# Carrying the queries through the key weights as fp32 matmuls on unsplit operands, with other loads in the first stage

## The chip, the cores and the metric

One Trainium2 chip, 8 cores, one launch. Each core computes 64 of the 512 tokens (every eighth), reads all weights itself, and no core waits for another. The metric is the time of the slowest core in device microseconds; the time before is 817.59 us, the median of three runs (814.31 to 818.98).

## The reference, cut to what matters

One decoder layer on x (512 x 2048), float32. Three head groups share one projection of h = RMSNorm(x): A (6 heads, dilated windows), B (4 heads, two softmax maps of 64 dimensions each, difference weighted by lambda) and C (6 heads, stick-breaking). Their outputs go through w_out, then an MLP with squared relu (w_mlp_in, w_mlp_out) and a final RMSNorm.

```python
h = rmsnorm(x, g_attn[l])
proj = h @ w_in[l]
...
logits = jnp.einsum('bihpd,bshpd->bphis', qi, k).astype(jnp.float32) * scale + bias   # B
...
z = jnp.einsum('bihd,bshd->bhis', qi, k).astype(jnp.float32) * scale                  # C
...
x = x + mixed @ w_out[l]
h = rmsnorm(x, g_mlp[l])
x = x + jnp.square(jax.nn.relu(h @ w_mlp_in[l])) @ w_mlp_out[l]
```

## The kernel before, in words

**No keys for A and C.** The scores q k^T are q (x W_k)^T = (q W_k^T) x^T. For A and C the kernel never makes keys: it carries each query of the core through the key weights into the space of x (the array `carried_ring`) and multiplies that by x transposed. B's keys are made for all 512 tokens, since its heads are narrow.

**Split operands.** TensorE reads most operands as fp32r, and accuracy is kept by splitting a value v into hi (v rounded by the write to fp32r) and lo = v - hi. ACT makes hi (L536; L533 for x, which is scaled by g) and DVE lo (L844; L840 for x). Loads come in units of 1 MB, split in two halves of 1024 columns; `split_order` (L86) is the one order of the halves that ACT, DVE, SP and TensorE all follow. A product of two split operands is three matmuls (`three`, L1181); where hi and lo of the queries stand side by side as 128 columns, it is two. True fp32 matmuls are used in small places: the turns of outputs by `halves` (L1406, 8 heads of 64 columns), the bias rows, the sums of squares.

**Stages.** (1) `first_phase` (L74): B's keys (`b_keys`, L1198) and all queries of the core (`project_q`, L1191), 48 halves; GpSimd squares x (L499, L502). At its end the query rows are scaled, split and turned (`turn_q`, L1209, between the last three b_keys), and B's keys are copied in two parts (L572, L889). (2) The carry stage: 48 items (`carry`, L1238: 8 matmuls of 128 columns each), 16 steps of two `add_scores` (L1257: 12 matmuls each), between them B's scores (L1284), transposes, softmax, C's sums. An item's way is: TensorE to bank; ACT copies the part of the lo queries (L586) and makes hi (L590); GpSimd subtracts (L507); DVE adds the bank and writes lo (L903). Three banks are in turn. (3) The weighing: x is weighted by the probabilities (`weigh`, L1372) and projected by wv (L1392). (4) w_out, the MLP, the final norm.

**Queues.** SP issues all unit loads in order (L433-L454), each after the slot it takes has been split: `slot_free` (L424) waits for the lo of the slot's last unit, and for the squares of x. There are 7 slots, and 4 more that open later in `work`; one of these waits for the stored bias rows (L437). Behind unit 9 stand x_own and eleven small loads (L457-L466). The bias values come from two matmuls of the table with one-hot columns, just ahead of the first carry; ACT copies them at item 2 (L628), stores them to DRAM (L631), and at item 6 loads them back skewed, two DMAs of 896 KB (L639). DVE needs them for the first logits (L908, item 15).

```python
        for i in range(4):
            cols = slice(P * (4 * (m % 2) + i), P * (4 * (m % 2) + i) + P)
            q = q_ac[:, (6 if m < ITEMS // 2 else 0) + (4 * (m % 3) + i) % 6, :, :]
            o = bank[4 + m % 3][:, P * i:P * i + P]
            for t in range(2):
                last = mm(o, w[:, t, cols], q.rearrange("p t q -> p (t q)"), t == 0)
```

## Time and profile before

| what | value |
|---|---|
| median of three runs | 817.59 us |
| profiled execution, slowest core (5): span | 819.1 us |
| nearest of the runs shown to that span | 818.98 us |
| spans of the eight cores | 795.4 to 819.1 us |
| busy: TensorE, its weight loads, DVE, ACT, GpSimd | 695.8, 538.5, 637.7, 550.0, 99.5 us |
| read from HBM | 226.53 MB, 277 GB/s over the span |
| granted TensorE clock, cores 0 to 3 and 4 to 7 (median) | 0.952 and 0.914 |

The span runs from the first to the last instruction of a core; for the profiled execution no time besides it is given, and the nearest run is 0.1 us away from it. Busy time of TensorE counts a matmul until its modelled end, so matmuls overlap, and its pace is read better from the distance of starts. The granted clock is a share of 2.4 GHz, averaged over a stretch: 0.5 is the lower level, 1.2 GHz.

### The profile page before, as it was taken

How to read it: one execution, taken by the hardware profiler on the slowest of the kernel's cores; microseconds unless marked ns; L12 is line 12 of the kernel's file. 1: busy time of each engine (PE TensorE's matmuls, PEld its weight loads, DVE VectorE, ACT ScalarE, POOL GpSimd, SP SyncE). 2: the span in 40 equal slices, each digit the busy share in tenths (PEclk: the TensorE clock that was granted, in tenths of full speed). 3: DMA queues.
4: the chain of work that ended last, by engine and by line, in shares of the span. 5: the costliest groups of instructions: out<-in, count | busy, mean ns of one | idle time of the engine just before them, and what ended most of it. 6: DMA issues, size and time to landing. Idle time of an engine off the chain costs nothing.

```text
span 819.1 us, 9203 instructions; the slowest of 8 cores (795.4 to 819.1 us)
## 1 busy us (share of the span) xinstructions
PE 695.8 (85%) x3282; PEld 538.5 (66%) x3282; DVE 637.7 (78%) x709; ACT 550.0 (67%) x748; POOL 99.5 (12%) x92
## 2 busy tenths in 40 slices
PE   2869999999999889998888899987877877778775
PEld 2646779999999879897556666654444544445442
DVE  3968976448755688887988899987887877777776
ACT  2737546557955577676776799877776777676674
POOL 7426612222422000000000000000000000000000
PEclk9987887668876999999996999999999999999998
DMA  8987893947552577678898999999999999999992
GB/s 255 332 265 266 269 305 114 272 118 238 167 154 103 194 257 278 238 267 272 278 333 304 327 342 342 344 323 345 345 345 327 344 343 345 327 340 341 344 348 69
DMA packets 33889, 227.71 MB, mean 278 GB/s; under 512 B 4932, under 2 KB 4932, under 8 KB 6772
## 3 DMA queue, kind: packets, MB, share of 16 engines
q1 hardware_dynamic: 32888, 225.24, 81.6%
q10 hardware_dynamic: 956, 1.89, 1.3%
q8 instruction: 26, 0.43, 0.2%
q14 instruction: 19, 0.16, 0.1%
HBM read 226.53 MB, written 0.58 MB: 277 GB/s over the span
## 4 chain that ended last, share of the span: by engine, by line
PE 40%; DMA 35%; DVE 16%; ACT 5%; issue 3%; SPq 1%; ACTq 0%; POOLq 0%; POOL 0%; DVEq 0%
PE bank L1169 39%; DMA work<-w_down 19%; DMA work<-w_up 11%; DVE w_parts L844 10%; DMA raw<-wq 4%; ACT w_parts L536 3%; DMA raw<-wkb 1%; DVE x_parts L844 1%; DVE x_parts L840 1%; ACT x_parts L536 1%; DVE probs_hi L844 0%; DVE work L1113 0%; SPq L451 0%; DVE carried_ring L1052 0%; DVE hidden L1123 0%
## 5 line engine op out<-in xcount | busy, mean ns | idle before, releaser
L844 DVE TENSOR_TENSOR w_parts<-raw,w_parts 128x1024 fp32r<-128x1024 f32 x258 | 318.0, 1267 | 60.8 <-ACT w_parts L536 60.4
L536 ACT ACTIVATE w_parts<-raw 128x1024 fp32r<-128x1024 f32 x258 | 262.5, 1054 | 97.7 <-DMA raw<-w_down 28.7
L1169 PE MATMUL bank<-w_parts,own_stationary 128*128 128x512 f32 x768 | 229.6, 437 | 56.5 <-DVE w_parts L844 55.4
L1169 PEld LDWEIGHTS bank<-w_parts,own_stationary 128*128 128x128 f32 x768 | 142.6, 202 | 138.9 <-DVE w_parts L844 113.8
L1169 PE MATMUL bank<-w_parts,hidden 128*128 128x512 f32 x512 | 147.7, 421 | 31.7 <-DVE w_parts L844 28.5
L844 DVE TENSOR_TENSOR w_parts<-work,w_parts 128x1024 fp32r<-128x1024 f32 x118 | 139.9, 1219 | 21.7 <-ACT w_parts L536 21.3
L1169 PEld LDWEIGHTS bank<-w_parts,hidden 128*128 128x128 f32 x512 | 88.3, 190 | 85.4 <-DVE w_parts L844 71.1
L536 ACT ACTIVATE w_parts<-work 128x1024 fp32r<-128x1024 f32 x118 | 120.3, 1053 | 34.4 <-DMA work<-w_down 16.5
L1169 PE MATMUL bank<-carried_ring,x_parts 128*128 128x384 f32 (+3 forms) x384 | 72.3, 352 | 0.0
L1169 PEld LDWEIGHTS bank<-carried_ring,x_parts 128*128 128x128 f32 x384 | 70.4, 247 | 0.0
L1169 PE MATMUL bank<-probs_hi,x_parts 128*128 128x512 f32 (+3 forms) x256 | 62.8, 318 | 3.8 <-DVE x_parts L844 3.8
L1169 PE MATMUL bank<-q_of_a_and_c,w_parts 128*128 128x128 f32 x384 | 65.7, 332 | 0.0
L1169 PEld LDWEIGHTS bank<-q_of_a_and_c,w_parts 128*128 128x128 f32 x384 | 62.0, 250 | 1.0 <-issue 1.0
L903 DVE TENSOR_TENSOR carried_ring<-bank,work 128x256 fp32r<-128x256 f32 x48 | 20.2, 421 | 48.0 <-POOL work L507 48.0
L507 POOL TENSOR_TENSOR work<-work,carried_ring 128x256 f32<-128x256 f32 x48 | 41.0, 855 | 121.7 <-ACT carried_ring L590 121.7
L586 ACT ACTIVATE work<-bank 128x256 f32<-128x256 f32 x48 | 18.8, 392 | 48.8 <-PE bank L1169 48.8
L840 DVE SCALAR_TENSOR_TENSOR x_parts<-raw,small,x_parts 128x512 fp32r<-128x512 f32 x48 | 41.6, 906 | 12.8 <-ACT x_parts L533 12.8
L1169 PEld LDWEIGHTS bank<-probs_hi,x_parts 128*128 128x128 f32 x256 | 45.5, 188 | 7.1 <-DVE x_parts L844 4.3
L725 ACT ACTIVATE carried_ring<-bank,small 128x512 fp32r<-128x512 f32 x32 | 22.1, 692 | 28.7 <-PE bank L1169 28.6
L1169 PE MATMUL bank<-probs_lo,x_parts 128*128 128x512 f32 (+3 forms) x128 | 41.3, 322 | 0.0
L1169 PE MATMUL bank<-x_parts,probs_hi 128*128 128x512 f32 x96 | 26.4, 438 | 14.7 <-DVE probs_hi L844 14.7
L533 ACT ACTIVATE x_parts<-raw,small 128x512 fp32r<-128x512 f32 x48 | 32.1, 724 | 8.6 <-DMA raw<-x_t 8.6
(171 smaller groups left out, 628.5 us busy)
## 6 DMA issues: line engine op xcount, KB each, us to landing
raw<-w_up SPq DMA_DIRECT2D x41, 1024.0 KB, 30.0
raw<-w_down SPq DMA_DIRECT2D x41, 1024.0 KB, 29.9
work<-w_up SPq DMA_DIRECT2D x23, 1024.0 KB, 29.9
work<-w_down SPq DMA_DIRECT2D x23, 1024.0 KB, 30.0
raw<-wq SPq DMA_DIRECT2D x16, 1024.0 KB, 16.8
raw<-wv SPq DMA_DIRECT2D x12, 1024.0 KB, 5.8
raw<-x_t SPq DMA_DIRECT2D x11, 1024.0 KB, 12.6
raw<-wkac SPq DMA_DIRECT2D x10, 1024.0 KB, 12.3
```

The source lines that it names most:

```text
L507: nc.gpsimd.tensor_tensor(from_lo[:, m % 3, :], from_lo[:, m % 3, :], carried[:, slot, 0, cols].bitcast(F32), ALU.subtract).then_inc(s_cd, 1)
L533: last = nc.scalar.activation(dst[:, cols], src[:, cols], ACT.Copy, scale=ga[:, fb:fb + 1])
L536: nc.scalar.activation(dst, src, ACT.Copy).then_inc(s_hi, 1)
L586: nc.scalar.activation(by_query(from_lo[:, m % 3, :]), src[:, :, 1, :], ACT.Copy).then_inc(s_cx, 1)
L725: nc.scalar.activation(weighted[:, n % Y_RING, :, 0, :], by_query(bank[Y_BANK[n % Y_RING]][:, :]), ACT.Copy, scale=ga[:, n % NK:n % NK + 1 ...
L840: last = nc.vector.scalar_tensor_tensor(lo[:, cols], src[:, cols], ga[:, fb:fb + 1], hi[:, cols].bitcast(F32), ALU.mult, ALU.subtract)
L844: nc.vector.tensor_tensor(lo, src, hi.bitcast(F32), ALU.subtract).then_inc(s_lo, 1)
L903: nc.vector.tensor_tensor(by_query(carried[:, slot, 1, cols]), src, by_query(from_lo[:, m % 3, :]), ALU.add)\
L1169: return nc.tensor.matmul(o, a, b, start=start, stop=True, skip_group_check=True)
```

## The change

What it does:

- wkac (the key weights of A and C) is no longer split. A half step s (32 of them) is 6 fp32 matmuls of 64 columns, one a head, from the loaded slot itself; the queries `q_ac` are kept whole. ACT writes hi of the carried queries from the bank, DVE lo from bank and hi; GpSimd has no part. SP waits for the carry (`s_c`) before it reuses a slot of wkac.
- B's queries and keys are whole as well: `b_scores` is one fp32 matmul a block instead of three. ACT and DVE copy two banks of B's keys each, and two banks of query rows each; `turn_q` is one fp32 matmul a head instead of two of fp32r.
- The bias matmuls stand first on TensorE, their input comes by one DMA on ACT's queue, ACT copies them after its first split, stores them after its third, and loads the skewed rows at split 45.
- x transposed (first pass) and B's key weights come in common units `xb`: half a unit of x and half a unit of weights. Eleven small loads become one, `smalls` (128 x 305 floats), behind unit 16.
- The clearing of the scores on GpSimd moves behind `turn_q`. The carried ring has four places instead of two times three.

```diff
-STEPS = NK
-ITEMS = 3 * STEPS
+STEPS = 2 * NK
+CARRIED_RING = 4
+BIAS_LOAD = 45
+WV_EARLY = 2
...
+        ORDER = [half for half in LOAD_ORDER if half[0] != "wkac"]
...
+            return ("xb", 2 * i + h) if kind == "wkb" or (kind == "xt" and i < 4) else (kind, i)
...
-                    sp.wait_ge(s_lo, POS[kind, i, 1] + 1)
-                    if kind == "xt" and i < 4:
-                        sp.wait_ge(s_xsq, 4 * i + 4)
+                    if kind == "wkac":
+                        sp.wait_ge(s_c, min((16 * i + 15) // 6 + 1, STEPS))
+                    else:
+                        sp.wait_ge(s_lo, SPLIT_OF[old])
+                    if kind == "xb":
+                        sp.wait_ge(s_xsq, 2 * i + 2)
...
-                    sp.wait_ge(s_brow, 16)
...
-                if u == 9:
+                if u == 10:
                     sp.dma_start(x_dup[:, :], x_own).then_inc(s_xdup, 16)
-                    sp.dma_start(gm, g_mlp).then_inc(s_small, 16)
...
-                    for n, v in enumerate((lam_q1, lam_k1, lam_q2, lam_k2)):
-                        sp.dma_start(lam_v[:, n, :], v.to_broadcast([P, 64])).then_inc(s_small, 16)
+                if u == 16:
+                    sp.dma_start(given[:, :], smalls).then_inc(s_small, 16)
...
+            pool.wait_ge(s_qt, 3)
+            nc.gpsimd.memset(scores, 0.0).then_inc(s_zero, 1)
...
+            act.dma_start(bias_ins, bias_in).then_inc(s_bin, 16)
...
+                if n == BIAS_LOAD:
+
+                    act.wait_ge(s_ss, 1)
+                    act.wait_ge(s_brow, 16)
+                    for i in range(2):
...
+                        act.dma_start(bias_rows_in[NQ * i:NQ * i + NQ, :, :], skewed).then_inc(s_bias, 16)
...
+            def carried_hi(s):
+
+                act.wait_ge(s_c, s + 1)
+                if s >= CARRIED_RING:
+                    act.wait_ge(s_sc, s - CARRIED_RING + 1)
+                nc.scalar.activation(carried[:, s % CARRIED_RING, 0, :], bank[4 + s % 3][:, 0:384], ACT.Copy)\
+                    .then_inc(s_ch, 1)
...
+            def carried_lo(s):
+
+                dve.wait_ge(s_ch, s + 1)
+                hi, lo = (carried[:, s % CARRIED_RING, t, :] for t in range(2))
+                nc.vector.tensor_tensor(lo, bank[4 + s % 3][:, 0:384], hi.bitcast(F32), ALU.subtract).then_inc(s_cl, 1)
...
-            split(1)
-            dve.wait_ge(s_sc, 2 * STEPS)
+            split(WV_EARLY)
+            dve.wait_ge(s_sc, STEPS)
...
+            pe.wait_ge(s_bin, 16)
+            for i in range(2):
+                mm(bank[i][0:14, 0:VEC // 2], tab, onehot[:, VEC // 2 * i:VEC // 2 * i + VEC // 2], True)\
+                    .then_inc(s_valp, 1)
...
+            def carry(s):
+
+                for u in sorted({UNIT["wkac", 6 * s // 16], UNIT["wkac", (6 * s + 5) // 16]}):
+                    pe.wait_ge(s_raw[SLOT[u]], 16 * LOADS[u])
...
+                for h in range(6):
+                    n = 6 * s + h
+                    w = raw_of(UNIT["wkac", n // 16])[:, P * (n % 16):P * (n % 16) + P]
+                    last = mm(bank[4 + s % 3][:, NQ * h:NQ * h + NQ], w, q_ac[:, (6 if s < STEPS // 2 else 0) + h, :], True)
                 last.then_inc(s_c, 1)
...
-                    last = three(b_score_psum(h, b), [kb_hi[:, h, keys], kb_lo[:, h, keys]],
-                                 [t[:, :, 0:SEEN[b]] for t in q], b == 0)
+                    last = mm(b_score_psum(h, b), kb[:, h, P * b:P * b + P], q[:, :, 0:SEEN[b]], True)
...
+            carry(0)
+            carry(1)
+            for s in range(STEPS):
...
+                add_scores(s)
+                if s + 2 < STEPS:
+                    carry(s + 2)
```

## Rows read from the trace of the kernel before

**Rows 1.** core by core: span and granted TensorE clock.

```profile
core 0: 798.4 us, clock 0.950
...
core 5: 819.1 us, clock 0.912
```

**Rows 2.** core 5, busy time by stretch (of each engine, clock, DMA share, GB/s).

```profile
23.00:107.00 84.00, 69.61 (x248) 52.53 (x249) 73.26 (x58) 47.81 (x57) 43.04 (x24) 0.84 0.87 285
...
126.00:271.00 145.00, 144.71 (x893) 144.45 (x892) 92.06 (x168) 91.77 (x199) 41.03 (x48) 0.72 0.54 168
...
377.00:819.00 442.00, 355.48 (x1340) 226.74 (x1340) 363.33 (x354) 319.29 (x368) 0.00 (x0) 0.97 0.95 320
```

**Rows 3.** first weighing matmuls, cores 0 and 5 (count: duration, first and last start).

```profile
L1169 PE MATMUL bank<-probs_hi,x_parts x112: 220/334/522, 251.2 to 299.6; 128*128 128x512 f32 x28, 128*128 128x384 f32 x28, 128*128 128x256 f32 x28, 128*128 128x128 f32 x28
...
L1169 PE MATMUL bank<-probs_hi,x_parts x72: 220/312/501, 271.7 to 299.9; 128*128 128x512 f32 x18, 128*128 128x384 f32 x18, 128*128 128x256 f32 x18, 128*128 128x128 f32 x18
```

**Rows 4.** a group of instructions of the carry stage, core 5 (count, busy us, mean ns).

```profile
L844 DVE TENSOR_TENSOR w_parts<-raw,w_parts 128x1024 fp32r<-128x1024 f32 x19 | 23.6, 1242 | 2.3 <-ACT w_parts L536 2.3
```

**Rows 5.** TensorE in order of time, carry stage of core 7 (start, duration).

```profile
205.97 1.07 PE L1169 MATMUL bank<-q_of_a_and_c,w_parts 128*128 128x128 f32 x8
206.88 1.74 PE L1169 MATMUL bank<-carried_ring,x_parts 128*128 128x384 f32 x12
...
168.68 1.95 PE L1169 MATMUL bank<-q_of_a_and_c,w_parts 128*128 128x128 f32 x8
170.43 1.99 PE L1169 MATMUL bank<-carried_ring,x_parts 128*128 128x384 f32 x6
```

**Rows 6.** TensorE in order of time, turning of the outputs, core 5.

```profile
337.42 1.90 PE L1169 MATMUL bank<-halves,work 128*128 128x64 f32 x16
339.12 0.47 PE L1169 MATMUL bank<-probs_hi,x_parts 128*128 128x512 f32 x1
```

**Rows 7.** groups of instructions of the carry stage, B's scores, core 5.

```profile
L1169 PE MATMUL bank<-q_of_b,probs_hi 128*128 128x128 f32 (+3 forms) x32 | 7.5, 329 | 0.0
L1169 PE MATMUL bank<-q_of_b,probs_lo 128*128 128x128 f32 (+3 forms) x16 | 5.2, 328 | 0.0
```

**Rows 8.** in order of time, end of the first stage, core 5.

```profile
123.08 2.06 ACT L572 ACTIVATE probs_hi<-bank 128x512 fp32r<-128x512 f32 x4 [1.81 <-PE bank L1169]
...
123.94 2.25 PE L1169 MATMUL bank<-work,table_rows 34*14 34x508 f32 x4
126.13 2.09 PE L1169 MATMUL bank<-q_of_a_and_c,w_parts 128*128 128x128 f32 x14
```

**Rows 9.** in order of time, TensorE's first matmuls, core 5.

```profile
14.74 7.83 PE L1169 MATMUL bank<-x_parts,probs_hi 128*128 128x512 f32 x24 [14.74 <-DVE probs_hi L844]
```

**Rows 10.** SP's queue in order of time, core 5 (issue, duration).

```profile
28.01 0.68 SPq L458 DMA_DIRECT2D small<-g_mlp  x1
...
38.04 2.37 SPq L466 DMA_DIRECT2D lambda_vectors<-lam_k  x1
40.46 4.60 SPq L454 DMA_DIRECT2D raw<-wq  x3
```

**Rows 11.** core 5 by stretch, before and after the loads stop, as rows 2.

```profile
40.00:52.00 12.00, 10.19 (x43) 7.79 (x43) 10.61 (x7) 4.29 (x6) 6.76 (x4) 1.00 0.72 204
...
20.00:40.00 20.00, 17.19 (x65) 12.50 (x64) 18.58 (x17) 14.83 (x17) 8.20 (x5) 0.91 0.99 337
```

**Rows 12.** TensorE in order of time around 58 us, core 5.

```profile
57.93 2.50 PE L1169 MATMUL bank<-w_parts,own_stationary 128*128 128x512 f32 x5 [5.50 <-DVE w_parts L844]
```

**Rows 13.** ACT in order of time, the first half of wq, core 5.

```profile
19.49 1.06 ACT L536 ACTIVATE w_parts<-raw 128x1024 fp32r<-128x1024 f32 x1 [7.85 <-DMA raw<-wq]
```

**Rows 14.** waits of core 0 in its carry stage (total, times, longest).

```profile
DVE work L908 <- DMA work<-bias_rows: 6.3, 1, 6.3
```

**Rows 15.** TensorE in order of time, start of the weighing, core 5.

```profile
271.74 0.50 PE L1169 MATMUL bank<-probs_hi,x_parts 128*128 128x512 f32 x1 [1.03 <-DVE x_parts L844]
```

**Rows 16.** core 7 by stretch, as rows 2.

```profile
160.00:200.00 40.00, 40.00 (x211) 40.00 (x212) 20.50 (x41) 19.07 (x44) 8.15 (x11) 0.60 0.58 184
```

More of the change, by code:

```diff
@@ L108, in split_order @@
             use("wkb", i // 2)
-    order += [("wkac", 0, 0), ("wkac", 0, 1), ("wkac", 1, 0)]
     for r in range(STEPS // 2):
-        halves = [("wkac", 3 * r + 3), ("xt", 8 + 2 * r), ("wkac", 3 * r + 4), ("wkac", 3 * r + 5), ("xt", 9 + 2 * r)]
-        if r == STEPS // 2 - 1:
-            halves[2:4] = [("wv", 0), ("wv", 1)]
-        for kind, half in halves:
-            if half < 24:
-                use(kind, half)
+        for half in range(24):
+            if 8 * half <= 12 * r + 11:
+                use("wkac", half)
+        use("xt", 8 + r)
     for half in range(3):
@@ L242, in build, with raw_half @@
             else:
-                BEFORE.append(oldest.pop(0))
+                BEFORE.append(min(held, key=LAST_USE.get))
+                held.remove(BEFORE[u])
                 SLOT.append(SLOT[BEFORE[u]])
-            oldest.append(u)
-        LOADS = [SLOT[:u + 1].count(SLOT[u]) for u in range(len(SLOT))]
+            held.append(u)
+        LOADS = [SLOT[:u + 1].count(SLOT[u]) - (SLOT[u] == SLOT[0]) for u in range(len(SLOT))]
+        def raw_half(half):
+            kind, i, h = half
+            u = UNIT[unit_of(half)]
+            part = h if UNITS[u][0] != "xb" else 0 if kind == "xt" else 1
+            return raw_of(u)[:, 1024 * part:1024 * part + 1024]
         def raw_of(u):
@@ L343, in build @@
                 done = (s_sc, 2 * (2 * (i - 4) + h + 1))
-            elif kind == "wkac":
-                done = (s_c, 2 * (2 * i + h) + 2)
             elif kind == "xk":
@@ L570, in _ @@
+            act.wait_ge(s_qt, 1)
+            nc.scalar.activation(q_ac[:, 6:12, :], by_query(bank[0][:, 0:384]), ACT.Copy).then_inc(s_qc, 1)
+            split(1)
             act.wait_ge(s_kb, NK)
-            for h in range(HEADS_B):
-                nc.scalar.activation(kb_hi[:, h, :], bank[4 + h][:, :], ACT.Copy).then_inc(s_kbh, 1)
+            act.wait_ge(s_brow, 16)
+            act.wait_ge(s_valp, 2)
+            for h in (0, 2):
+                nc.scalar.activation(kb[:, h, :], bank[4 + h][:, :], ACT.Copy).then_inc(s_kbr[0], 1)
@@ L611, in a_probs_hi @@
                     .then_inc(s_ph[0], 1)
-            for m in range(ITEMS):
-                carried_hi(m)
-                if m == 6:
+            for s in range(STEPS):
+                carried_hi(s)
+                if s == 4:
                     act.wait_ge(s_kss, 1)
@@ L831, in split @@
                     done[0] += 1
-                    src = raw_of(UNIT[kind, i])[:, 1024 * h:1024 * h + 1024]
+                    src = raw_half(half)
                     dve.wait_ge(s_hi, done[0])
@@ L942, in a_probs_lo @@
                     .then_inc(s_pl[0], 1)
-            for m in range(ITEMS):
-                carried_lo(m)
-                if m == 7:
+            for s in range(STEPS):
+                carried_lo(s)
+                if s == 5:
                     dve.wait_ge(s_kroot, 1)
@@ L1211, in turn_q @@
                 first, heads = ((10, 6), (0, 6), (6, 4))[i]
-                pe.wait_ge(s_qrl, 4)
-                pe.wait_ge(s_idr, 2)
+                pe.wait_ge(s_halves, 1)
+                pe.wait_ge(s_qr[0], 2)
+                pe.wait_ge(s_qr[1], 2)
                 for h in range(heads):
-                    for part in (q_rows_hi, q_rows_lo):
-                        last = mm(bank[i][:, NQ * h:NQ * h + NQ], part[:, P * (first + h):P * (first + h) + P],
-                                  halves_r[:, :], part is q_rows_hi)
+                    last = mm(bank[i][:, NQ * h:NQ * h + NQ], q_rows[:, P * (first + h):P * (first + h) + P],
+                              halves[:, :], True)
                 last.then_inc(s_qt, 1)
+            pe.wait_ge(s_bin, 16)
+            for i in range(2):
+                mm(bank[i][0:14, 0:VEC // 2], tab, onehot[:, VEC // 2 * i:VEC // 2 * i + VEC // 2], True)\
+                    .then_inc(s_valp, 1)
             for what, i in first_phase():
```

377 lines of the change are left out of this document (153 added, 224 removed).

## The prediction, made before the changed kernel was run

> **What bounds the kernel now.** I began with the spans of the eight cores: they differ by over 20 us, and the granted TensorE clock differs with them [rows 1]. The time of a run is that of the slowest core, so the sum is made for core 5. Next, the busy time by stretch on core 5 [rows 2]: up to 107 us the queries of the core's tokens and B's keys are projected, with DVE busy for 73 of 84 us and TensorE for 70; then the carry stage, in which TensorE is busy for 144.7 of 145 us while DVE and ACT are each busy for 92; last, the two output projections, where the DMA engines are busy for 95%. The third view is where the weighing of x begins on two cores [rows 3]: core 0 begins at 251.2 us and ends 547.2 us later (798.4), core 5 at 271.7 us and ends 547.4 us later (819.1). So what follows the carry stage takes the same time on a fast and on a slow core, and what is won or lost ahead of it reaches the end one for one. The change touches nothing behind it but the two early splits of wv. The whole sum is therefore made for the first 271 us of core 5.
>
> **What goes off the side engines.** 24 halves of wkac are no longer split: here 19 splits of w_parts cost DVE 23.6 us [rows 4] (the others stand in other groups), and GpSimd's 48 subtractions go, which are all of its 41.0 us there [rows 2], with 48 copies of ACT. None of that is on the path of core 5: in this stage TensorE was idle for 0.3 us [rows 2]. I cost it at nothing, and TensorE's own work is the cover.
>
> **TensorE in the carry stage.** Before, an item is 8 matmuls of 128 columns; on core 7 at full clock 8 of them start within 0.91 us, 114 ns each, and at a low clock within 1.75 us, 219 ns each [rows 5]. After, a half step is 6 fp32 matmuls of 64 columns. Such matmuls are in this trace: the turning of the outputs has 8 of them, recorded as 16, and the next matmul starts 1.70 us after the first, 106 ns a record [rows 6]. So an fp32 matmul is two records, and 192 of them are 384 records, as many as the 384 of before. At 106 against 114 ns the gain is between 0 and 3 us; I take 0, since both are nearly the same and at a low clock I have only the old kind in a long row.
>
> That is the place where a rule speaks against the change. The Trainium skill, FP8 and Floating Point Precision, TensorE Precision Notes, says that true fp32 takes four passes through the array. Were each pass a weight load and a record of its own, the carry would have 768 instead of 384 and cost 41 us more at 106 ns; the row shows two records for a matmul, so the sum goes by the row.
>
> B's scores fall from 48 matmuls of three products each [rows 7] to 16 fp32 ones, 32 records. The stage has 893 records in 145 us, 162 ns each; 16 fewer are **-2.6 us** (-1.8 at full clock, -3.5 at 219 ns).
>
> **Between the stages.** The two bias matmuls (four records) stand ahead of the first carry and take TensorE from 123.94 to 126.13 us [rows 8]: **-2.2 us**. At their new place they cost nothing: TensorE is idle until 14.74 us [rows 9], and the load they wait for is 137 KB on ACT's own queue. ACT makes their two copies between its first and second split, while the first half of the B weights is still landing. The other new steps there are shorter chains (two copies on each of ACT and DVE in place of four and four in turn), covered by the b_keys before them, and carry(0) needs one copied B bank, where ACT made four in 2.06 us [rows 8], so about 0.5 us under the last turn of the queries. I take 0.
>
> **The first stage.** SP's queue has eleven small DMAs behind x_own: the first is issued at 28.01 us, the last at 38.04, and the next load of wq only at 40.46 [rows 10]. The DMA engines then run dry: from 40 to 52 us they move 204 GB/s against 337 in the 20 us before [rows 11], so 12 x (1 - 204/337) = 4.7 us of loading is missed. At its end TensorE has waited 5.5 us for the split of wq [rows 12]. After, one DMA of 153 KB takes their place, seven units later. What keeps it from being worth more is DVE, which is nearly full on both sides of the gap. Bounds: 0 (DVE absorbs it) and 10.7 us (all that DVE is idle in the 84 us of the stage [rows 2]); I take **-5 us**, near the loading missed and the wait seen. What is late next is DVE's split.
>
> With x paired with the B weights, the first wq lies behind 1.5 MB instead of 2.5 MB. ACT waited 7.85 us for it, to 19.49 us [rows 13], yet TensorE is with the first two blocks of B keys until 14.74 + 7.83 = 22.57 us [rows 9]. Bounds 0 and -3 us (1 MB at 337 GB/s); I take **-1 us**.
>
> **What is moved or newly waited for.** The load of the bias rows (two DMAs of 896 KB on ACT's queue) goes from item 6 of the carry to split 45 of the first stage, so it lands before the first logits. On core 0 DVE waited 6.3 us for it [rows 14]; core 5 did not, so there it gives 0, but fast cores win these 6 us on top. SP's wait for the stored rows goes as well. In its place SP waits for the carry itself before it reuses a slot of wkac, and behind that wait stand the loads of x and wv; the stage moves 168 GB/s on average, half of what the engines do elsewhere [rows 2], so I cost it at 0. The clearing of the scores on GpSimd moves behind the turning of the queries; ACT reads it several steps later: 0. In the hand-over to the weighing TensorE waited 1.03 us for DVE's split of x [rows 15]. Now half steps are shorter and the same four products of C's probabilities and three splits follow one another on DVE: **+1 us**, bounds 0 and +3.
>
> **Sum:** -2.6 - 2.2 - 5 - 1 + 1 = -9.8 us. The profiled execution has a span of 819.1 us, 1.5 above the median of 817.6; 819.1 - 9.8 = 809.3, less 1.5, about **808 us**. (About 0.5%, 4 us, can be told from no change here.)
>
> **The rivals.**
> *The clock comes back.* Core 0 reached the weighing 20.5 us before core 5 [rows 3], with the same work and a clock of 0.950 against 0.912 [rows 1]; core 5 was granted 0.72 in its carry stage [rows 2]. With three engines less busy it may be granted more. I price it at 12 us, some 0.6 of that distance: 796. For it: the stages before and after were granted 0.84 and more [rows 2]. Against: TensorE's own stream is as dense as before. Chance 0.15.
> *The first stage gives nothing.* DVE is 87% busy there [rows 2] and absorbs the loads that come earlier: only -3.8 us stay, 814. Against: DVE itself waited in that gap, as its 10.6 busy of 12 us show [rows 11]. Chance 0.13.
> *Slower: the carry runs at a lower clock.* Between 160 and 200 us core 7 was granted 0.60 and did 211 records in 40 us, 190 ns each [rows 16]. If the fp32 stream is granted that throughout, 877 records take 167 us instead of 142: +24, so 832. It decides from 178 ns a record, which is where the 9.8 us and 0.5% more are gone. For it: this very stage has the lowest clocks of the trace. Against: the fp32 turns of [rows 6] ran at 106 ns. Chance 0.07.
> *Slots held too long.* Key weights now hold their slot until they are multiplied; if each of the 12 units came 1 us late, 12 us are lost: 820. The stage asks for half the bandwidth. Chance 0.05.
> *Four records for a matmul.* 384 records more in the carry at 106 ns: +41 at the least, 849. The Trainium skill's four passes, read as four records, would be this. The two records of [rows 6] speak plainly against it. Chance 0.02.
> My forecast keeps 0.58.
>
> **How the numbers follow.** The forecast's own bounds are 808 with -3 (carry), -5.7 and +5 (the gap), -2 and +1 (start), -1 and +2 (hand-over), not all at once: 801 to 815. To hold 8 in 10 the range takes in the returned clock and the empty first stage: 794 to 819. Faster than 813.5: the forecast, the returned clock and a third of the empty first stage: 0.77. Slower than 821.7: the lower clock, the four records and a part of the held slots: 0.10. Between: 0.13.
>
> **What would show it.** Two records of 64 columns for each carry matmul, 106 to 114 ns apart at full clock, and a carry stage of about 140 us on the slowest core with TensorE full. No gap in SP's queue near 30 us and over 320 GB/s from 40 to 52. No bias matmuls ahead of the first carry, and its start at about 118 us instead of 126. No wait of DVE for the bias rows on any core. Weighing to end still 547 us. I am wrong if the carry's records lie further apart than the old ones at the same clock, if TensorE waits for DMA in the carry, or if the first stage ends as late as before.

## The result and the profile after

The changed kernel takes 780.3 us (median of 4, 779.2 to 782.0) where the kernel before takes 818.3 (814.3 to 832.2, the first three being the ones shown ahead): ratio 0.957, 95% interval 0.955 to 0.960. That is 38 us won where I forecast 10, and it lies outside my range. Ratios with an interval, here and below, leave out the executions in which one die (cores 0 to 3 or 4 to 7) is held up by a lower clock or the whole run is over 1.5% above the fastest of its kernel; medians keep them. The size of the gain depends on chip and execution. On the chip of a later experiment the same kernel took 776.9 us once and 799 to 803 in four further executions, in which cores two by two were granted about 0.93 over the run instead of 0.97; in the one of them that was profiled these cores stood at 0.81 for part of the run. The kernel before took 822.1 there (median), so the gain was 45 us once and 19 to 23 in the other four. On two chips where no profile of this case shows a core at 0.81, the changed kernel with one small edit took 785.7 us against 814.8 and 784.1 against 816.5: 29 and 32 us.

I read the cores first. The two dies and all eight cores now agree within 3 us, where [rows 1] had 798 and 819 us.

```profile
core 3: 778.2 us, clock 0.971
...
core 5: 775.3 us, clock 0.977
...
die 0 (median of its cores): 777.7 us, clock 0.972
die 1 (median of its cores): 775.4 us, clock 0.973
```

Next, core 5 by stretch, to set beside [rows 2] and [rows 11] (columns as there). The third line is the first stage, the fourth the carry stage from its first matmul to the first weighing matmul, the fifth the tail.

```profile
20.00:40.00 20.00, 15.83 (x67) 11.96 (x66) 19.42 (x15) 12.08 (x13) 11.63 (x7) 1.00 1.00 335
40.00:52.00 12.00, 10.85 (x46) 8.10 (x45) 12.00 (x9) 6.71 (x8) 6.96 (x4) 1.00 1.01 337
23.00:107.00 84.00, 70.31 (x289) 52.14 (x289) 74.06 (x59) 47.55 (x58) 41.00 (x26) 0.98 0.98 326
113.60:221.80 108.20, 106.12 (x877) 105.87 (x876) 63.86 (x130) 57.37 (x115) 3.08 (x1) 1.00 0.66 214
325.00:775.00 450.00, 360.92 (x1370) 230.86 (x1368) 366.14 (x357) 320.86 (x370) 0.00 (x0) 0.97 0.95 317
```

The reader is to see three things. The clock of the carry stage is 1.00 (2.4 GHz) where it was 0.72, and the stage is done in 108.2 us. Its 877 records are the 893 of before less the 16 of B's scores, as forecast. In the first stage the clock rose from 0.84 to 0.98. The groups of the stage say how the fp32 carry is recorded (mean of one, then idle time):

```profile
L1152 PE MATMUL bank<-q_of_a_and_c,raw 128*128 128x64 f32 x352 | 44.4, 276 | 0.0
...
L888 DVE TENSOR_TENSOR carried_ring<-bank,carried_ring 128x384 fp32r<-128x384 f32 x32 | 17.8, 556 | 32.5 <-ACT carried_ring L601 32.5
```

The carry has 384 such records (these 352, and 32 more, the turned queries of A and first ones being named by another tile), two for each of its 192 matmuls. The start of the weighing answers to [rows 3] and [rows 15]. Core 3 is the last to begin it now, 2.1 us behind core 5, and all eight begin within 2.7 us; before, cores 0 and 5 were 20.5 us apart, and all eight lay within 21.

```profile
221.82 0.50 PE L1152 MATMUL bank<-probs_hi,x_parts 128*128 128x512 f32 x1 [1.61 <-DVE x_parts L841]
```
```profile
223.95 0.50 PE L1152 MATMUL bank<-probs_hi,x_parts 128*128 128x512 f32 x1 [1.61 <-DVE x_parts L841]
```

(Core 5 above, core 3 below.) So the gain of core 5, in us, is this:

| | before | after | |
|---|---|---|---|
| first carry begins | 126.1 | 113.6 | -12.5 |
| carry stage | 145.6 | 108.2 | -37.4 |
| weighing to the end | 547.4 | 553.5 | +6.1 |
| span | 819.1 | 775.3 | -43.8 |

From slowest core to slowest core it is 819.1 to 778.2, -40.9.

**Where the carry stage of before lost its time.** The prediction took the 0.72 of this stage as one number. Divided by clock, it is made of stretches at 0.50, at 0.81 and at 1.00. Core 5 of the kernel before, one stretch at half clock and the next at 0.81:

```profile
152.40:176.20 23.80, 23.80 (x107) 23.80 (x106) 9.98 (x20) 11.51 (x25) 4.76 (x6) 0.50 0.79 206
176.20:230.20 54.00, 54.00 (x383) 54.00 (x382) 43.25 (x79) 41.35 (x86) 19.46 (x21) 0.81 0.58 184
```

A record takes 222 ns in the first (23.8 us by 107), 141 in the second, and 123 in the whole stage after (108.2 by 877). Adding up the granted clock over the stage, core 5 had 54.6 us at 0.50 (1.2 GHz), 73.3 at 0.81 and 17.7 at full clock. At half clock it did 246 records, 24 us slower than at 123 ns; at 0.81 some 520, 9 us slower; with 2 us for B's scores that is some 35 of the 37.4. And the other seven cores, the fast ones too, had 24 to 44 us at half clock in this stage; on average all eight had 33. After the change no core has any. Over all eight cores the stage took 134.3 us on average before and 108.3 after. As an estimate from these profiles, 16 of the 26 us are the half clock (about half of the 33 us), 4 are waits of TensorE (6.4 us idle before, 2.1 after), 4 the stretches at 0.81 and 2 B's scores. Core 0 of before shows how such a stretch begins (a wait on its bias rows, [rows 14], then half clock up to 171.7, then full):

```profile
161.50:167.20 5.70, 0.24 (x4) 0.12 (x2) 0.81 (x2) 0.66 (x2) 0.72 (x1) 0.80 0.51 167
167.20:171.70 4.50, 4.50 (x20) 4.50 (x21) 3.82 (x11) 2.42 (x5) 0.74 (x1) 0.50 0.21 33
171.70:206.00 34.30, 33.95 (x277) 33.72 (x277) 32.01 (x54) 31.20 (x66) 14.58 (x15) 1.00 0.55 212
```

But few of the stretches begin like this one. The eight cores together had 267 us at half clock in this stage, in 24 stretches. Six of them, 41 us, began behind a wait of TensorE of 1 us or more. Eight, 99 us, one on each core, began within 2.5 us of the first carry. Ten, 126 us, began later, eight of them with TensorE full for 7 us ahead, the other two behind waits of 0.5 and 0.8 us. Core 2 of before, as an example of the last kind, ahead of its fall and behind it:

```profile
222.00:230.00 8.00, 8.00 (x68) 8.00 (x67) 4.35 (x10) 3.54 (x10) 2.20 (x3) 1.00 0.46 144
230.00:247.00 17.00, 17.00 (x77) 17.00 (x75) 8.97 (x20) 11.15 (x25) 3.67 (x5) 0.50 0.31 109
```

What raised the clock is what the experiments ask. "Half-clock time" below is the time granted 0.50 between first carry and first weighing matmul, mean over the eight cores of the profiled execution: before 33 us, changed 0.

### The profile page after: what moved, and what is told of

It is laid out like the page before. It is cut to its first block, busy times and chain, and to the rows that moved or that the text cites. A ratio compares the mean times of both kernels' runs of the same rounds, so it can differ in the third digit from the quotient of the medians.

```text
span 778.2 us, 8925 instructions; the slowest of 8 cores (775.3 to 778.2 us)
## 1 busy us (share of the span) xinstructions
PE 653.8 (84%) x3266; PEld 496.9 (64%) x3266; DVE 602.0 (77%) x662; ACT 510.2 (66%) x655; POOL 51.8 (7%) x44
## 4 chain that ended last, share of the span: by engine, by line
DMA 37%; PE 36%; DVE 17%; ACT 6%; issue 3%; SPq 1%; ACTq 0%; DVEq 0%
PE bank L1152 35%; DMA raw<-w_down 20%; DMA raw<-w_up 12%; DVE w_parts L841 10%; DMA raw<-xb 5%; ACT w_parts L535 3%; DVE x_parts L837 2%; DVE x_parts L841 1%; ACT x_parts L535 1%; SPq L465 1%; DVE work L1096 0%; DVE probs_hi L841 0%; DVE probs_lo L841 0%; ACT x_parts L532 0%; DVE carried_ring L1035 0%
## 5 line engine op out<-in xcount | busy, mean ns | idle before, releaser
L841 DVE TENSOR_TENSOR w_parts<-raw,w_parts 128x1024 fp32r<-128x1024 f32 x238 | 288.3, 1249 | 54.2 <-ACT w_parts L535 53.6
L535 ACT ACTIVATE w_parts<-raw 128x1024 fp32r<-128x1024 f32 x238 | 241.2, 1052 | 90.3 <-DMA raw<-w_down 31.9
L1152 PE MATMUL bank<-carried_ring,x_parts 128*128 128x384 f32 (+3 forms) x384 | 56.6, 296 | 0.5 <-DVE carried_ring L888 0.5
L1152 PEld LDWEIGHTS bank<-carried_ring,x_parts 128*128 128x128 f32 x384 | 53.4, 190 | 0.6 <-DVE carried_ring L888 0.6
L601 ACT ACTIVATE carried_ring<-bank 128x384 fp32r<-128x384 f32 x32 | 15.7, 491 | 48.4 <-PE bank L1152 48.4
L1152 PE MATMUL bank<-q_of_a_and_c,raw 128*128 128x64 f32 x352 | 44.4, 276 | 0.0
L888 DVE TENSOR_TENSOR carried_ring<-bank,carried_ring 128x384 fp32r<-128x384 f32 x32 | 17.8, 556 | 32.5 <-ACT carried_ring L601 32.5
L1152 PEld LDWEIGHTS bank<-q_of_a_and_c,raw 128*128 128x128 f32 x352 | 41.6, 192 | 0.0
L532 ACT ACTIVATE x_parts<-raw,small 128x512 fp32r<-128x512 f32 x44 | 29.2, 713 | 13.6 <-DMA raw<-xb 12.5
L1152 PE MATMUL bank<-w_parts,carried_ring 128*128 128x256 f32 x256 | 36.8, 287 | 0.5 <-DVE work L1008 0.5
L1035 DVE SCALAR_TENSOR_TENSOR carried_ring<-bank,small,carried_ring 128x512 fp32r<-128x512 f32 x32 | 23.9, 747 | 15.6 <-ACT carried_ring L722 15.5
```

What stands on the lines that cost most here:

```text
L532: last = nc.scalar.activation(dst[:, cols], src[:, cols], ACT.Copy, scale=ga[:, fb:fb + 1])
L535: nc.scalar.activation(dst, src, ACT.Copy).then_inc(s_hi, 1)
L601: nc.scalar.activation(carried[:, s % CARRIED_RING, 0, :], bank[4 + s % 3][:, 0:384], ACT.Copy)\
L841: nc.vector.tensor_tensor(lo, src, hi.bitcast(F32), ALU.subtract).then_inc(s_lo, 1)
L888: nc.vector.tensor_tensor(lo, bank[4 + s % 3][:, 0:384], hi.bitcast(F32), ALU.subtract).then_inc(s_cl, 1)
L1035: nc.vector.scalar_tensor_tensor(weighted[:, n % Y_RING, :, 1, :], by_query(bank[Y_BANK[n % Y_RING]][:, :]), ga[:, n % NK:n % NK + 1], wei ...
```

## The experiments

The expectations name three theories: "stream" (the kind of matmul in the carry stage sets the clock), "side engines" (the work taken off ACT, DVE and GpSimd does) and "first stage" (its denser run does).

**Which kind of matmul?** First run: the changed kernel with the old kind, on a resident tile in place of weights and queries; it leaves out the true scores of A and C.

```diff
-  last = mm(bank[4 + s % 3][:, NQ * h:NQ * h + NQ], w, q_ac[:, ...], True)
+  for t in range(2):
+      last = mm(bank[4 + s % 3][:, NQ * h:NQ * h + 2 * NQ], stand_in[:, P * (n % 8):P * (n % 8) + P],
+                stand_in[:, P * h:P * h + P], t == 0)
```

> The changed kernel, with each fp32 carry matmul of 64 columns replaced by two f32r matmuls of 128 columns (384 in all, as before), stationary and moving operand taken from a resident f32r tile; the side engines stay unloaded. Theory 'stream' (what TensorE runs in the carry stage sets its granted clock): the stage falls to a granted clock of 0.72 to 0.90 as before, carry to weighing takes 122 to 145 us instead of 108, time 794 to 815. Theory 'side engines' (the load taken off DVE, ACT and GpSimd is what gave the clock back) and theory 'first stage' (its denser run did): clock stays at 1.00, stage 108 to 112 us, time 779 to 784.

It took 774.7 us at best (median 787.8), half-clock time 0, and 108.4 to 108.5 us of carry stage on each of the six cores at full clock, against 108.2 to 108.3: a 64-column fp32 matmul and two f32r ones of 128 columns cost the same, and they do not move the clock. Second run: the kernel before with the new kind.

```diff
-  for t in range(2):
-      last = mm(o, w[:, t, cols], q.rearrange("p t q -> p (t q)"), t == 0)
+  last = mm(o[:, 0:NQ], w[:, 0, cols].bitcast(F32), q[:, 0, :].bitcast(F32), True)
```

> The kernel before, with each pair of f32r carry matmuls of 128 columns replaced by one fp32 matmul of 64 columns on the hi parts (two records each, as many as before; the lo products are left out); all splits, copies and GpSimd subtractions stay. Theory 'stream': the carry stage is granted 0.97 to 1.00, takes some 115 to 120 us, time 785 to 793. Theory 'side engines' and theory 'first stage': the clock stays at 0.7 to 0.9, slow cores still reach the weighing at 260 to 272 us, time 808 to 820.

It took 819.5 us at the median of eleven (the kernel before beside it 820.3; ratio 0.988, 0.981 to 0.994, from four of the eleven), half-clock time 32 us. The theory "stream" fell in both runs.

**Does the load of the side engines do it?** The changed kernel with work put back on them:

```diff
+  for cols in ((slice(0, 896), slice(0, 256)) if s % 4 < 3 else (slice(0, 256),)):
+      nc.scalar.activation(waste[:, cols], x_dup[:, cols], ACT.Copy).then_inc(s_wa, 1)
...
+  nc.vector.tensor_tensor(waste[:, 896:1792], x_dup[:, 0:896], x_dup[:, 1024:1920], ALU.subtract)
...
+  nc.gpsimd.tensor_tensor(waste[:, 1792:2048], x_dup[:, 0:256], x_dup[:, 1024:1280], ALU.subtract)
```

> The changed kernel with the work of before put back on the side engines in the carry stage (24 copies of 896 columns and 32 of 256 on ACT, 24 subtractions of 896 on DVE, 48 of 256 on GpSimd, on data nobody needs). Theory 'side engines': granted clock in the stage 0.72 to 0.90, weighing begins at 235 to 265 us, time 794 to 815. Theories 'stream' and 'first stage': clock stays at 1.00, weighing begins at 221 to 225 us, time 779 to 784.

808.8 us (799.0 to 820.9), half-clock time 23 us: as "side engines" expected. On the four cores that were not at 0.81 in this stage it took 124.4 to 128.8 us instead of 108.3; on three of them TensorE waited 5.8 us more and stood at half clock for 21.7. But the stretches tell more. Core 6:

```profile
113.70:188.80 75.10, 73.88 (x609) 73.42 (x608) 60.17 (x100) 61.57 (x119) 37.02 (x36) 1.00 0.62 203
188.80:192.00 3.20, 0.30 (x4) 0.16 (x3) 3.20 (x4) 2.02 (x4) 1.25 (x2) 0.87 0.53 174
191.20:218.50 27.30, 26.53 (x115) 26.54 (x116) 13.34 (x23) 8.45 (x16) 4.99 (x5) 0.50 0.46 149
218.50:235.40 16.90, 16.90 (x143) 16.90 (x141) 11.55 (x21) 12.58 (x26) 4.96 (x6) 1.00 0.31 122
```

For 75 us DVE is busy for 80% and ACT for 82%, more than in the carry stage of before [rows 2], and the clock is 1.00. Then TensorE waits some 3 us for DVE, and 27 us at half clock follow, with TensorE busy for 26.5 of them. So it is not the load as such: side work makes TensorE wait, and the wait is paid for a second time in clock, at 237 ns a record (27.3 by 115) where 118 stood after. The other profiles bear this out. In all twenty, up to 8 us ahead of the weighing, TensorE waited for 1.5 us or more at one go 34 times while its clock was not at half, and 34 times half clock followed within 4 us; of 21 waits of 1.0 to 1.5 us, 7 were followed.

**The gap in SP's queue.** The eleven small loads put back:

```diff
+  for c0, c1 in SMALL_COLS:
+      sp.dma_start(given[:, c0:c1], smalls[:, c0:c1]).then_inc(s_small, 16)
```

> The changed kernel with the one DMA of small inputs replaced by eleven small ones right behind x_own, as before. My prediction priced this gap at 5 us (bounds 0 and 10.7): rate from 40 to 52 us back at about 204 GB/s, first carry 5 us later, time 785. If DVE absorbs the loads missed: 780. Theory 'first stage' adds that the granted clock in the carry stage falls too: 790 or more.

The gap is there, 14 us of SP's queue:

```profile
28.77 14.04 SPq L471 DMA_DIRECT2D small_inputs<-smalls  x11
42.85 0.91 SPq L466 DMA_DIRECT2D raw<-wq  x2
```

Yet core 4 still moved 288 GB/s from 40 to 52 us (332 with one load), and the first carry began at 111.9 to 115.1 us, against 113.0 to 115.7 with one load. The half-clock time was 0, which speaks against "first stage" as far as this gap goes. 775.0 us at best, 786.7 at the median, with cores at 0.81 (two of the eight in the profile). My -5 us is 0 here.

**Baseline, and two matmuls at the entry.** Three kernels and the changed one as baseline ran on one chip. The added code stands ahead of carry(0); the second kernel has 128 in place of 34 and 14.

```diff
+  for i in range(2):
+      mm(bank[3][0:14, 0:VEC // 2], x_dup[0:34, 0:14], x_dup[0:34, VEC // 2 * i:VEC // 2 * i + VEC // 2], True)
```

> The changed kernel once more, beside the three below on the same chip, as their baseline: 775 to 782 us, no low clock between first carry and weighing on any core, carry to weighing 108.3 us.

> The changed kernel with two fp32 matmuls of the shape of the bias matmuls of before (34 rows, 14 columns of the array, 508 moving columns, four records) put ahead of the first carry; nobody needs their result. My prediction's price: 2.2 us and nothing else, 780 to 783. Theory 'entry' (a stretch in which TensorE waits or uses little of the array is what drops its granted clock, and the drop lasts far longer than the stretch): a stretch of 7 to 17 us at half clock begins within 4 us of them on every core, carry to weighing takes 114 to 120 us, time 786 to 793.

> The same two matmuls in the same place with 128 rows and 128 columns of the array, 508 moving columns again. They take TensorE the same 2.1 us. If the small array is what counts in the entry, the clock stays at 1.00 and the time is 2 us over the baseline, 778 to 784. If the hand-over itself or the fp32 stream of 508 columns counts, it falls as in the run with the small array.

The baseline took 776.9 us at best, the median being 799.4; the small array 796.3 (792.4 to 799.3), the full array 775.9 at best, 780.3 in the middle. Since the 0.81 moves these medians, I go by the entry, core 3 of either (small, then full):

```profile
113.40:115.50 2.10, 2.10 (x8) 0.53 (x7) 1.34 (x3) 1.30 (x4) 1.65 (x1) 1.00 0.64 166
117.00:127.20 10.20, 10.20 (x46) 10.20 (x46) 3.09 (x5) 2.70 (x5) 0.00 (x0) 0.50 0.01 4
```
```profile
111.30:113.40 2.10, 2.10 (x9) 1.18 (x9) 1.47 (x3) 1.44 (x4) 1.52 (x1) 1.00 0.98 202
115.00:125.00 10.00, 10.00 (x85) 10.00 (x84) 4.75 (x8) 4.32 (x8) 0.00 (x0) 1.00 0.42 136
```

The added matmuls take 2.1 us in either kernel and TensorE waits in neither. Behind the small array, six of eight cores fell to half clock, for 3 to 10 us, where I had expected all; behind the full one, none. So TensorE can fall to half clock without a wait, behind busy matmuls on a corner of its array. The price is small: on the two cores otherwise at full clock that fell, the stage took 111.5 and 113.1 us instead of 108.3.

**The late load of the bias rows.** The whole block at split 45 was moved to step 4 of the carry stage.

```diff
-                if n == BIAS_LOAD:
...
+                if s == 4:
```

> The changed kernel with the load of the bias rows issued at step 4 of the carry stage, as before, instead of in the first stage. DVE should wait 4 to 10 us for it ahead of the first logits and TensorE behind it. By my prediction's price that wait is all: up to 8 us, 780 to 788. Theory 'entry or wait' (any wait of some us of TensorE drops the clock afterwards): a stretch of 7 to 17 us at half clock follows within 4 us of the wait's beginning, which adds 3 to 8 us, time 785 to 796.

797.8 us (787.7 to 809.9). On core 7 (the wait, the low stretch, what follows):

```profile
153.40:160.10 6.70, 0.30 (x3) 0.20 (x3) 0.78 (x2) 0.00 (x0) 0.00 (x0) 0.61 0.63 229
154.90:165.20 10.30, 4.88 (x20) 4.51 (x21) 5.81 (x13) 1.19 (x3) 0.00 (x0) 0.50 0.27 105
165.20:231.00 65.80, 64.01 (x526) 63.76 (x525) 42.15 (x85) 38.52 (x74) 0.00 (x0) 1.00 0.59 216
```

Three cores waited 1.3 to 6.4 us at one go and each fell right then, for 7 to 14 us. A fourth, core 6, waited 0.9 and 0.7 us and didn't fall; nor did the four others, which ran at 0.81 there.

**Taken out of the kernel before.** First the bias matmuls, cut from 508 columns to 8 (the bias table then lacks its values):

```diff
-  mm(bank[i][0:14, 0:VEC // 2], tab[:, :], onehot[:, VEC // 2 * i:VEC // 2 * i + VEC // 2], True)
+  mm(bank[i][0:14, 0:8], tab[:, :], onehot[:, VEC // 2 * i:VEC // 2 * i + 8], True)
```

> The kernel before, with its two bias matmuls ahead of the first carry cut from 508 moving columns to 8 (the bias table is then left out of the result). Prediction's price: 2 us earlier and no more. Theory 'thin stretch' (waits of TensorE and matmuls on a corner of the array drop the granted clock to half for far longer than they last): the low stretch that begins within 4 us of the first carry on all eight cores disappears or gets shorter by half or more, carry stage 5 to 8 us shorter on each core, time 3 to 9 us less than before; the low stretches at 150 to 190 us stay.

812.6 against 814.8 us at the median, ratio 1.000 (0.997 to 1.003): nothing. The low stretch at the entry stayed on seven cores, 7 to 14 us each. Then, on top of it, the wait for the bias rows (loaded from wkac with the first item, so other values):

```diff
-                if m == 6:
+                if m == 0:
...
+  act.dma_start(work[NQ * i:NQ * i + NQ, 3584:5632], wkac[2 * i][0:NQ, :]).then_inc(s_bias, 16)
```

> The same, and the load of the bias rows issued with the first carry item from a tensor that is there already (same bytes, other values). No wait of DVE for it, none of TensorE. Theory 'thin stretch': on cores at full clock the low stretch at 162 to 173 us goes too, these cores begin the weighing at 228 to 240 us instead of 250 to 257; whole time 790 to 808, held up by cores granted 0.81. Theory 'side engines after all': low stretches stay in the carry stage without any thin stretch ahead of them.

808.5 us, ratio 0.992 (0.989 to 0.995); with only the bias matmuls cut it was 812.6 on this chip. On core 7 the place of the old stretch (core 0 of before is shown above) is at full clock:

```profile
125.00:138.70 13.70, 13.41 (x62) 13.16 (x61) 9.42 (x14) 8.46 (x19) 5.14 (x6) 0.50 0.70 145
138.70:160.00 21.30, 21.30 (x179) 21.30 (x179) 12.96 (x26) 15.16 (x34) 7.35 (x8) 1.00 0.90 292
160.00:172.00 12.00, 12.00 (x101) 12.00 (x100) 9.73 (x19) 9.35 (x24) 5.11 (x6) 1.00 0.39 139
```

This holds on all eight cores: the stage takes 122 to 126 us where it took 126 to 131 in the kernel with only the bias matmuls cut. As means of eight cores, the stage is 5.2 us shorter; TensorE waits 4.4 us less, and its half-clock time goes from 24.3 to 20.5 us, so the wait itself was the larger part. The stretch at the entry and later ones (206 to 247 us) stay, half-clock time 20 us.

**B's scores** as three f32r products again, in the changed kernel:

```diff
-                    last = mm(b_score_psum(h, b), kb[:, h, P * b:P * b + P], q[:, :, 0:SEEN[b]], True)
+                    last = three(b_score_psum(h, b), [k, k], [q[:, :, 0:SEEN[b]]] * 2, b == 0)
```

> The changed kernel with B's scores as 48 f32r matmuls of three products again (on a resident tile), 16 records more. Prediction's price: 1.8 us at full clock, 777 to 784 on fast executions, carry to weighing 110 us. If these narrow matmuls drop the clock (on two cores of the kernel before a low stretch follows them with no wait ahead), a stretch at half clock follows at 135 to 160 us, and the stage takes 114 to 120 us.

785.7 us at the median; 110.1 us of carry stage on every core, 893 records, clock 1.00. The term is 1.8 us, and these narrow matmuls bring no half clock. **Three things back at once** (the small array, the late bias load, these scores):

> The changed kernel with three things of before put back at once: matmuls of the bias matmuls' shape ahead of the first carry, the late load of the bias rows, and B's scores in three products; the side engines stay unloaded. Theory 'thin stretch': low stretches at the entry and at 150 to 170 us on nearly every core, 15 to 30 us of half clock in the stage, as in the kernel before, carry to weighing 120 to 130 us on cores otherwise at full clock, time 790 to 805. If the load of the side engines is needed for them: 0 to 10 us of half clock.

797.9 us, ratio to the kernel before 0.977. Half-clock time 12 us, from 0 (two cores) to 24: more than "side engines needed" allows, less than the kernel before has. Stage 110 to 124 us.

**The rest of it.** The turns of the queries as f32r matmuls in the changed kernel, and, in the kernel without bias matmuls and bias wait, as fp32 ones; then the side work of the carry stage cut there, with and without that.

```diff
-  last = mm(bank[i][...], q_rows[:, ...], halves[:, :], True)
+  for t in range(2):
+      last = mm(bank[i][...], stand_in[:, P * (h + t):P * (h + t) + P], halves_r[:, :], t == 0)
```
```diff
+                    elif kind == "wkac":
+                        nc.scalar.activation(dst[:, 0:64], src[:, 0:64], ACT.Copy).then_inc(s_hi, 1)
```

> The changed kernel, with each of the 16 fp32 matmuls that turn the queries (two records each) replaced by two f32r ones with 64 moving columns (on a resident tile): as many records, as long. If this stream is the thin one: a low stretch of 7 to 14 us begins within 5 us of the first carry on most cores, carry to weighing 112 to 116 us instead of 108.3. If not: no low stretch, time as the changed kernel (777 to 785).

> The kernel before without bias matmuls and without the wait for the bias rows, and the queries now turned by one fp32 matmul of the hi part each instead of two f32r ones. If the f32r turns are the thin stretch: the low stretch of 10 to 14 us behind the first carry goes, stage 116 to 118 us instead of 123, and the low stretches from 206 us on stay. If not: stage 122 to 126 us as before this edit.

> As f2, and the side work of the carry stage cut: the 24 splits of the A and C key weights to 64 of 1024 columns on ACT and DVE, 45 of the 48 copies on ACT and all subtractions on GpSimd to a quarter. Theory 'waits for the side engines': the low stretches from 206 us on go too, the stage takes 108 to 112 us at full clock, time 782 to 792, so that the changed kernel's carry stage is reached with the old matmuls. If TensorE's own stream is what brings the late ones: they stay, stage 114 to 118 us.

> The same cut of the side work, with the old f32r turns of the queries. Expected by the same theory: the low stretch behind the first carry stays (10 to 14 us), the late ones go, stage 115 to 118 us, time 790 to 800.

The turns do nothing either way: 784.1 us with a stage of 108.3 to 108.4 in the changed kernel; 806.7 (ratio 0.989) with the entry stretch still there in the one of before. The cut of the side work does something: 800.2 us (0.981, 0.978 to 0.984) with old turns, 802.6 (0.985, 0.979 to 0.992) with new ones; the stage shrinks to 116 to 119 us on fifteen of the sixteen cores. With the new turns on both sides and on the same chip, it goes from 123.2 to 118.2 us on average, and TensorE waits 3.0 us less and stands at half clock for 14.9 us instead of 18.3. Half-clock time is 15 us with either kind of turns. Core 3 with old turns:

```profile
122.60:136.30 13.70, 13.70 (x63) 13.55 (x63) 6.28 (x14) 6.35 (x19) 1.94 (x6) 0.50 0.74 146
136.30:221.60 85.30, 85.30 (x708) 85.30 (x708) 51.57 (x128) 49.23 (x151) 14.09 (x37) 1.00 0.65 232
221.60:225.00 3.40, 3.40 (x16) 3.40 (x16) 0.92 (x2) 1.72 (x4) 0.32 (x1) 0.50 0.86 352
```

TensorE is full throughout, the entry stretch is there as before, and at 221.6 us the clock falls from 1.00 with no wait ahead of it. My expectation that the late ones would go was half right: three cores of eight had none, five one of 3 us.

**The row of short matmuls at the entry.** In that last kernel the first scores were moved ahead of items 3 and 4; in the changed kernel 24 more carry matmuls were put ahead of the first.

```diff
+            add_scores(0, 0)
             for step in range(1, STEPS):
```
```diff
+            for n in range(24):
+                mm(bank[3][:, NQ * (n % 8):NQ * (n % 8) + NQ], w, q_ac[:, 6 + n % 6, :], True)
```

> The kernel of f4 (the one before without bias matmuls, without the wait for the bias rows, with little side work), with its first scores moved ahead of the carry items 3 and 4: 24 records of carry in a row instead of 40. If the long row of short matmuls drops the clock: no low stretch behind the first carry, or one of at most 7 us, on most cores; the stage takes 109 to 113 us instead of 116.5 to 119, time 790 to 797 against 800. If not: the low stretch of 10 to 14 us stays.

> The changed kernel with 24 more fp32 matmuls of the carry's own kind (48 records, 5.4 us, nobody needs them) in a row ahead of its first carry. By their own time: 785 to 790 and no low clock. If the long row of short matmuls drops the clock: a low stretch of 3 to 14 us begins within 5 us of the first carry on most cores, and the time is 788 to 797.

The first took 817.8 us (ratio 1.001): TensorE now waited 3.5 us for the split of x within the stretch, and the stretch was 14 to 17 us long. Yet on six of its cores it began within 2 us of the first carry, so before any row of matmuls had got long. The second speaks against the row as well: no low stretch at the entry on any core. It took 801.8 us; all its cores were granted 0.81 for some 70 us or more, where the stage takes 124.0 to 124.3 us against 118.4 to 118.8 for such cores without the extra row, about the 5.4 us of the row itself.

## Why the prediction was wrong

**The step that failed** is "None of that is on the path of core 5 ... I cost it at nothing, and TensorE's own work is the cover". The cover holds for the work on core 5, and the sum then took the granted clock of before, 0.72, as given. In its place the stage ran at 1.00 and took 108.2 us where the prediction had about 140. Shown: a wait of TensorE in this stage costs itself and a stretch at half clock behind it (side load put back: 3 us, then 27 at half clock; late bias rows: up to 6.4, then 10). Taking the wait for the bias rows out of the kernel before gave 0.8%, some 7 us; I had priced it at 0 since core 5 didn't wait, though five of the other cores waited for it in TensorE too, 1.9 to 6.5 us, and had a half-clock stretch behind that. Cutting the side work shrank the stage of that kernel by 5 us; in the whole time it gave 3 us on one chip (0.989 to 0.985, two intervals that overlap) and 9 us from one chip to another (0.992 to 0.981). TensorE was idle for only 0.3 us there on core 5 [rows 2], which is why I looked no further: on core 0 it was 9 of 131.6. That doesn't account for the whole gain: most of the half-clock time of before began without such a wait, as the count above shows, and why it went is open.

**The rival nearest to what happened**, the clock comes back, had a chance of 0.15 and was priced at 12 us. Its outcome is shown; its reason, three engines less busy, holds only as far as their work made TensorE wait. Its size went wrong because it took core 0 as the end of the scale. Core 0 had 31 us at half clock itself. The end was its last row shown above: 277 records in 34.3 us at full clock, 124 ns each. At that, 877 records are 109 us, not 131.

**The first stage** gained 12.5 us on core 5, where I had 8.2 with the bias matmuls. The -5 for the small loads was 0 (the run with eleven of them back). What core 5 won instead is in part its clock, 0.84 to 0.98 in the rows of that stretch. From 20 us on, every core had 14 to 21 us at half clock ahead of the first carry before, and 3 to 10 after; core 0, with 20 before and 7 after, began the carry 6.6 us sooner. What share of these 6.6 is clock, and which of the other edits there (x paired with B's weights, slots freed in another order) makes the rest, was not tried. The bias matmuls are 2.1 us by their own time, as forecast, but cutting them out of the kernel before gave nothing that can be measured.

**Terms that held.** Carry in fp32 against f32r: 108.3 against 108.5 us a stage, priced at 0. B's scores: 1.8 us, priced at 2.6 with the mean of a slow stage and at 1.8 for full clock. Two records for an fp32 matmul. No wait of TensorE for a DMA in the carry stage: SP's wait for the carry costs nothing. The hand-over to the weighing waits 1.61 us instead of 1.03: +0.6 where I took 1. The slower rival, a carry at 0.60, didn't come.

**The tail is not the same.** "Weighing to end still 547 us" missed by 6: 552.8 to 556.6 us on the eight cores, 545.0 to 550.3 before. That cores 0 and 5 had the same tail before, 547.2 and 547.4 [rows 3], made it look more constant than it is. After the change the cores begin the weighing within 2.7 us of each other, before within 21. In the profiles of this case where they begin within 7 us, the mean tail is 551.0 to 555.6 us (six profiles, two of them with the old carry, 551.6 and 552.9); where they are 13 us or more apart, it is 547.5 to 552.4 (fourteen profiles). So it may be that cores in step get in each other's way in a stage bound by loads. That is argued from the profiles; no run changed the spread alone. A rival stands beside it: the whole run moves the same bytes, but a core of the changed kernel moves 168.9 MB of them behind its first weighing matmul, one of the kernel before 167.6, and at 306 GB/s the 1.3 MB are an estimated 4 us. Against it: with these 168.9 MB the mean tails of the changed kernel and its variants run from 548.3 to 555.6 us.

**Open.** What causes the half-clock stretch behind the first carry in the kernel before (7 to 17 us, beginning within 8 us of it, on every core but one in the profiles of that kernel and its variants) stays unsettled: not the bias matmuls, not the kind of the turns or of the carry, not the amount of side work, not the length of the row of carry matmuls. From the last variant of the kernel before (800 us) to the changed one (780 to 784) it makes up 5 to 7 of the remaining 16 to 20 us. Open too are the later stretches of the kernel before that began with TensorE full (126 us over eight cores). On the chips without 0.81 they came to 65 us in the kernel before without bias matmuls, to 61 and 51 without the wait for the bias rows as well (old and new turns), and to 17 and 24 with the side work cut too. So side work has a share in them though TensorE shows no wait ahead of them; by what way is not shown.

## What to carry to other kernels

Before costing a change, add up the granted clock over the stage, core by core, and ask of the fastest core too how far it is from the time of its records at full clock; that distance is the most that a better clock and fewer waits can give. A wait of a few us in a stage of short matmuls had two prices here, its own and the stretch at half clock behind it. Not every stretch at half clock comes from a wait, so look at what stands ahead of each one. And take each small wait on the cores that show it, not only on the slowest one: it may be the slow core of the next execution.

## What the hardware showed that I had not expected

- Half clock lasted far longer than what came before it: 27.3 us behind a 3-us wait, 10.2 behind 2.1 us of matmuls on 34 x 14 of the array, and nearly all this with TensorE busy. At the hand-over to the weighing, which runs longer matmuls, the stretches behind waits of 1.6 to 2 us were 3 to 7 us long, and only 79 of 137 such waits had one.
- 2.1 us of matmuls on a corner of the array (34 rows, 14 columns) were followed by half clock on six of eight cores; the same columns through the whole array on none.
- Not each fall has a wait ahead: core 5 of before fell at 152.4 us with TensorE full, and so did core 2 of the repeated changed kernel at 221.5 us, both from 0.81. Core 2 of before (at 230.0 us) and core 3 of the kernel with little side work (at 221.6 us) fell like this from 1.00.
- A third value of the granted clock beside 0.50 and 1.00 is 0.81. The Trainium skill, TensorE: Matmul & The Clock Gate, Seeing it yourself, tells of a peak-current limit that takes a whole die to 13/16 of the clock once three of its cores run dense matmuls. The value agrees with the 0.81 here. Its extent does not: in the repeated changed kernel cores 2, 3, 6 and 7 were granted 0.81, two of each die, while cores 0, 1, 4 and 5 ran the same matmuls at 1.00, and in the profiled execution of the changed kernel no core was held at it in the carry stage. What sets it in is not shown; some 70 us of it in the carry stage cost 10 us (118.5 against 108.3), as much as most edits here.
